# Two stacks of a hybrid model on one core: experts' rows gathered straight from the tokens, one set of squares for two norms, and modulation chunks in the mixers

### What is the reference?

```python
def rmsnorm(x, g):
    return x * lax.rsqrt(jnp.mean(x * x, axis=-1, keepdims=True) + EPS) * g

def hierarchical_moe(h, ...):            # t: 256 tokens x 1024
    g_idx = jnp.argmax(t @ w_grp + b_grp, axis=-1)          # one of 4 groups for each token
    top_logit, top_idx = lax.top_k(in_grp, 2)               # two of that group's 8 experts
    weights = jax.nn.softmax(top_logit, axis=-1) * p_grp
    ...
    hid = jax.nn.silu(einsum('td,edf->tef', t, w_gate)) * einsum('td,edf->tef', t, w_up)
    y = y + einsum('tef,efd->td', hid * combine[:, sl, None], w_down)

def first_block(x, c, ...):
    c_act = jax.nn.silu(c)
    for layer in range(2):
        mod = c_act @ w_ada[layer] + b_ada[layer]            # six parts of 1024
        sh_mix, sc_mix, g_mix, sh_ffn, sc_ffn, g_ffn = jnp.split(mod[:, None, :], 6, axis=-1)
        h = rmsnorm(x, norm_mix_g[layer]) * (1.0 + sc_mix) + sh_mix
        x = x + g_mix * token_mixer(h, ...)
        h = rmsnorm(x, norm_ffn_g[layer]) * (1.0 + sc_ffn) + sh_ffn
        x = x + g_ffn * hierarchical_moe(h, ...)
    return rmsnorm(x, final_norm_g)

def second_block(x, ...):
    ...                                                      # its own c_2 and modulations
    h = rmsnorm_2(x, norm_g[0, 0]) * (1.0 + sc_m) + sh_m     # the first thing done with x
```

### What was edited?

Each token now knows its two slots within its group's experts (`token_slot`), and VectorE makes a selection matrix for four experts at a time directly over all 256 tokens (`picked`), so that the gather multiplies the tokens' rows `h_tok` in two halves of 128 tokens; the step that collected a group's rows is gone. An expert has 48 slots in place of 64 (the operand still reads 64 columns at steps of 48). If an expert had more tokens than slots, the kernel would take its other branch, which computes all experts densely, as it did with 64. The group's pick and the weights' turning stand later. The final norm of the first block and the first norm of the second block take their scales from one set of squares, with weights g² + eps and with eps² in place of eps; x itself is scaled with the final norm later. Of the modulation chunks, ten of a layer's span are computed in each mixer in place of eight, two in place of four in each experts' stage, and the order of the weight stream follows that.

```diff
-EXPERT_SLOTS = 64
+EXPERT_SLOTS, EXPERT_STEP = 48, 64
+HALF_SLOTS = 4 * EXPERT_SLOTS
+GATHERED = HALF_SLOTS + EXPERT_STEP - EXPERT_SLOTS
...
-MOE_ADA = (0, 4, 8, 12)
+MOE_ADA = (4, 8)
...
-        beside = {("in", l, "bc"): 4, ("in", l, "tok"): 5, ("in", l, "rg"): 6, ("in", l, "z1"): 7, ("out", l, 1): 8,
-                  ("gate_up", l, 0, 0): 9, ("gate_up", l, 0, 1): 10, ("gate_up", l, 0, 2): 11}
+        beside = {("in", l, "bc"): 4, ("in", l, "tok"): 5, ("in", l, "hg"): 6, ("in", l, "z0"): 7, ("out", l, 0): 8,
+                  ("out", l, 1): 9, ("gate_up", l, 0, 0): 10, ("gate_up", l, 0, 1): 11, ("gate_up", l, 0, 2): 12,
+                  ("gate_up", l, 1, 0): 13}
...
             if key in beside:
-                out.append(("ada", l, beside[key]))
...
-                out.append(("ada", 1, i) if l == 0 else ("ada_2", 0, i))
+                i = beside[key]
+                out.append(("ada", l, i) if i < 12 else after(l, i - 12))
+            elif key in [("gate_up", l, p, 1) for p in MOE_ADA]:
+                out.append(after(l, 2 + MOE_ADA.index(key[2])))
...
-        self.pick2, self.w_pick, self.w_tmp = take(N_SLOTS), take(N_SLOTS), take(N_SLOTS)
+        self.pick2, self.token_slot = take(2, 2, HALF_SLOTS), take(N_GROUPS, 2, 2)
...
-                def group_rows(g, c, bank):
-                    for b in range(2):
-                        ins = pe.matmul(bank[:, :], mo.pick[:, b, g * P:(g + 1) * P], mo.h_tok[:, b, 512 * c:512 * (c + 1)],
-                                        start=(b == 0), stop=(b == 1))
-                    ins.then_inc(*PE.tick(("group_rows", l, g, c)))
-
                 def gather(g, half, i, bank):
 
-                    pe.wait_ge(*at("pick2", l, g))
-                    pe.wait_ge(*at("h_group", l, g, i // 2))
+                    pe.wait_ge(*at("pick2", l, g, half))
                     for j in range(2):
                         k = 2 * i + j
-                        ins = pe.matmul(bank[:, j * T:(j + 1) * T], mo.h_group[:, k * P:(k + 1) * P],
-                                        mo.pick2[:, half * T:(half + 1) * T], start=True, stop=True)
+                        for b in range(2):
+                            ins = pe.matmul(bank[:, j * T:j * T + HALF_SLOTS], mo.h_tok[:, b, k * P:(k + 1) * P],
+                                            mo.pick2[:, half, b, :], start=(b == 0), stop=(b == 1))
...
                     if p % PAIRS == 0:
                         if g:
                             pe.wait_ge(*at("gathered", l, g, 0, 3))
-                        turn_weights(g)
-                        yield
-                        pe.wait_ge(*at("w_pick_t", l, g))
                         gather(g, 1, 0, misc)
                         yield
                         pe.wait_ge(*at("gathered", l, g, 1, 0))
                         gather(g, 1, 1, misc)
                         yield
-                    elif p % PAIRS == 1:
                         pe.wait_ge(*at("gathered", l, g, 1, 1))
                         gather(g, 1, 2, misc)
                         yield
-                        pe.wait_ge(*at("gathered", l, g, 1, 2))
+                        if g == 0:
+                            pe.wait_ge(*at("gathered", l, 0, 1, 2))
+                            pe.wait_ge(*at("pick", l))
+                            send(0, misc)
+                            yield
+                    elif p % PAIRS == 1:
+                        pe.wait_ge(*at("gathered", l, g, 1, 2)) if g else pe.wait_ge(*at("sent_copy", l, 0))
                         gather(g, 1, 3, misc)
                         yield
+                        pe.wait_ge(*at("gathered", l, g, 1, 3))
+                        turn_weights(g)
+                        yield
                         if g < 2:
-                            pe.wait_ge(*at("gathered", l, g, 1, 3))
+                            pe.wait_ge(*at("w_pick_t", l, g))
                             turn_pick(g)
                             yield
-                    elif p % PAIRS == 2:
-                        pe.wait_ge(*at("pick_t", l, g)) if g < 2 else pe.wait_ge(*at("gathered", l, g, 1, 3))
-                        if g + 1 < N_GROUPS:
-                            send(g + 1, misc)
-                            yield
-                            pe.wait_ge(*at("sent_copy", l, g + 1))
-                            group_rows(g + 1, 0, misc)
-                            yield
-                            pe.wait_ge(*at("h_group", l, g + 1, 0))
-                            group_rows(g + 1, 1, misc)
-                            yield
-                            pe.wait_ge(*at("h_group", l, g + 1, 1))
-                    elif g + 1 < N_GROUPS:
+                    elif p % PAIRS == 2 and g + 1 < N_GROUPS:
+                        pe.wait_ge(*at("pick_t", l, g)) if g < 2 else pe.wait_ge(*at("w_pick_t", l, g))
+                        send(g + 1, misc)
+                        yield
+                    elif p % PAIRS == 3 and g + 1 < N_GROUPS:
+                        pe.wait_ge(*at("sent_copy", l, g + 1))
                         gather(g + 1, 0, 0, misc)
...
-                            rows = q * P + 64 * j
-                            ins = pe.matmul(bank[64 * j:64 * j + 64, :], mo.gath[:, half, k, rows:rows + 64],
+                            rows = (2 * q + j) * EXPERT_SLOTS
+                            ins = pe.matmul(bank[64 * j:64 * j + 64, :], mo.gath[:, half, k, rows:rows + EXPERT_STEP],
...
+                def twice_normed():
+
+
+                    pe.wait_ge(*at("final_weights"))
+                    for k in range(KT):
+                        pe.wait_ge(*at("sq", norm, k))
+                        ins = pe.matmul(banks[3][:, 0:T], final[:, k:k + 1].broadcast_to([P, P]), squares[:, k, :],
+                                        start=(k == 0), stop=(k == KT - 1))
+                    ins.then_inc(*PE.tick(("ms", norm + 1, KT - 1)))
+
...
+                    if l == DEPTH - 1:
+                        twice_normed()
+                    mean_square(norm, range(KT), banks[5 if l == DEPTH - 1 else 2])
 
...
-            mean_square(5, range(KT), banks[7])
...
+                later = iter([(i, parts) for i in range(6, 14) for parts in ((0, 1), (2, 3))])
+
+                def more(n=1):
+                    for _ in range(n):
+                        chunk(*next(later))
...
                 gmat(1)
-                chunk(6, (0, 1))
+                more()
                 decayed(0)
+                more()
...
-                chunk(10, (2, 3))
+                more(2)
...
-                chunk(11)
+                more(2)
...
+                    if g in (1, 2):
+                        more()
...
+            def picked(l, g, half):
+
+                if g:
+                    vec.wait_ge(*at("gather", l, g - 1, half, 3))
+                numbers = col("slot_no", half * 4 * EXPERT_STEP, 4 * EXPERT_STEP)
+                numbers = numbers.rearrange("p (e n) -> p e n", n=EXPERT_STEP)[:, :, 0:EXPERT_SLOTS]
+                for b in range(2):
+                    rows = mo.pick2[:, half, b, :].rearrange("p (e n) -> p e n", n=EXPERT_SLOTS)
+                    ts(rows, numbers, mo.token_slot[:, g, b, 0:1], None, ALU.is_equal, None)
+                    stt(rows, numbers, mo.token_slot[:, g, b, 1:2], rows, ALU.is_equal, ALU.add,
+                        *[("pick2", l, g, half)] * b)
...
-                def sent(g, bank):
+                def sent(g):
 
                     vec.wait_ge(*at("sent", l, g))
-                    copy(mo.sent, bank[:, 0:4], ("sent_copy", l, g))
-                    ts(mo.pick2, slots, mo.sent[:, 0:1], None, ALU.is_equal, None)
-                    stt(mo.pick2, slots, mo.sent[:, 1:2], mo.pick2, ALU.is_equal, ALU.add, ("pick2", l, g))
+                    copy(mo.sent, misc[:, 0:4], ("sent_copy", l, g))
...
-                sent(0, banks[5])
-                h_group(0, 1)
+                        ada(12 * (l + 1) + 2 + MOE_ADA.index(p), parts)
+
+                picked(l, 0, 1)
                 gathered(0, 0, 1, banks[1])
                 gathered(0, 0, 3, banks[3])
-                weigh()
-                weighed(0)
+                tt(mo.rank[:, :, :], mo.rank[:, :, :], mo.eq4[:, :, :], ALU.mult)
+                reduce(mo.slot[:, :, :], mo.rank[:, :, :], ALU.add)
+                for b in range(2):
+                    ts(mo.pick[:, b, :], slots, mo.slot[:, b, :], None, ALU.is_equal, None, *[("pick", l)] * b)
...
                     if p % PAIRS == 0:
+                        gathered(g, 1, 1, misc)
+                        if g == 0:
+                            sent(0)
+                            weigh()
+                            weighed(0)
+                    elif p % PAIRS == 1:
+                        if p > 1:
+                            y_group((p - 2) // PAIRS)
+                        gathered(g, 1, 3, misc)
                         vec.wait_ge(*at("w_turned", l, g))
```

(134 more changed lines are left out.)

9 lines of the change are left out of this document (removed).

### Where does the old version spend its time?

The page is one execution under the profiler, slowest core; times in us unless marked ns, Lnnn a source line. Parts: engine busy times, 40 slices in busy tenths (PEclk is TensorE's granted clock), DMA queues, the critical chain, the costliest instruction groups (busy, mean ns, idle before and its releaser), DMA issues. The chain is left out here.

```text
span 1745.4 us, 18889 instructions
## 1 busy us (share of the span) xinstructions
PE 1653.6 (95%) x7420; PEld 1132.2 (65%) x7420; DVE 758.8 (43%) x1458; ACT 428.6 (25%) x690; POOL 20.4 (1%) x23
## 2 busy tenths in 40 slices
PE   3999899999989998999999899999998999899997
PEld 3767743333367676333334688788886778788886
DVE  7766533233147674332331366576632541333301
ACT  4234211111042332111110462322202223322211
POOL 0100000000001000000000000000000000000000
PEclk9999899999999998999999999999999999999999
DMA  9647469999951673799999238577673223233340
GB/s 407 251 187 322 190 250 409 420 422 420 422 196 64 243 311 145 309 407 420 422 420 424 109 142 341 235 296 311 266 308 145 97 97 145 97 145 145 105 160 24
DMA packets 54527, 446.30 MB, mean 256 GB/s; under 512 B 6304, under 2 KB 6304, under 8 KB 6944
## 3 DMA queue, kind: packets, MB, share of 16 engines
q1 hardware_dynamic: 54432, 445.00, 63.3%
HBM read 443.93 MB, written 1.05 MB: 255 GB/s over the span
## 5 line engine op out<-in xcount | busy, mean ns | idle before, releaser
L442 PE MATMUL bank<-normed,weight_ring 128*128 128x256 f32 x1728 | 380.7, 384 | 18.4 <-ACT normed L1856 18.4
L442 PEld LDWEIGHTS bank<-normed,weight_ring 128*128 128x128 f32 x1728 | 332.5, 193 | 66.5 <-DVE normed L1208 20.3
L1245 DVE SCALAR_TENSOR_TENSOR weight_ring<-weight_ring,parameter_table 128x1024 f32<-128x1024 f32 x192 | 237.1, 1279 | 26.7 <-DMA weight_ring<-weights 26.7
L812 PE MATMUL bank<-weight_ring,arena 128*64 128x512 f32 x1024 | 244.3, 601 | 1.7 <-DVE arena L1216 1.7
L1216 DVE COPY arena<-bank 128x512 f32<-128x512 f32 (+3 forms) x136 | 78.8, 580 | 328.9 <-PE bank L735 102.2
L1856 ACT ACTIVATE arena<-bank,parameter_table 128x256 f32<-128x256 f32 (+1 forms) x182 | 101.5, 557 | 414.7 <-PE bank L442 211.3
L1208 DVE SCALAR_TENSOR_TENSOR arena<-bank,parameter_table,arena 128x255 f32<-128x255 f32 (+2 forms) x236 | 113.7, 482 | 185.5 <-ACT arena L1856 179.0
L1860 ACT ACTIVATE arena<-bank 128x512 f32<-128x512 f32 x120 | 71.6, 597 | 435.0 <-PE bank L735 136.1
L514 PE MATMUL bank<-normed,weight_ring 128*128 128x256 f32 (+1 forms) x672 | 154.2, 384 | 0.0
L1165 PE MATMUL bank<-arena,weight_ring 128*128 128x256 f32 x704 | 154.2, 379 | 0.0
L812 PEld LDWEIGHTS bank<-weight_ring,arena 128*64 128x64 f32 x1024 | 65.7, 136 | 128.6 <-issue 128.5
(11 more groups left out here) (156 smaller groups left out, 1381.4 us busy)
## 6 DMA issues: line engine op xcount, KB each, us to landing
weight_ring<-weights SPq DMA_DIRECT2D x310, 1024.0 KB, 10.0
weight_ring<-weights SPq DMA_DIRECT2D x43, 2048.0 KB, 9.2
weight_ring<-weights SPq DMA_DIRECT2D x16, 1408.0 KB, 6.2
parameter_table<-table SPq DMA_DIRECT2D x1, 3679.0 KB, 33.5
residual<-x_t SPq DMA_DIRECT2D x1, 1024.0 KB, 14.1
y_t<-residual SPq DMA_DIRECT2D x4, 256.0 KB, 2.1
parameter_table<-table SPq DMA_DIRECT2D x1, 727.5 KB, 4.1
weight_ring<-weights SPq DMA_DIRECT2D x2, 32.0 KB, 25.5
```

Of the source, the lines that this page charges most:

```text
L442: ins = pe.matmul(bank[0:width, (m - m0) * T:(m - m0 + 1) * T], w[:, k, m * P:m * P + width], rhs[:, k, :], start=start, stop=(k == nk - 1 ...
L812: ins = pe.matmul(bank[64 * j:64 * j + 64, :], mo.gath[:, half, k, rows:rows + 64], wv[:, 2 * kk + j, :], start=(k == 0), stop=(k == KT - 1))
L1245: vec.scalar_tensor_tensor(out=w, in0=w, scalar=col("one"), in1=row, op0=ALU.mult, op1=ALU.mult, accum_out=mods[:, 4 * j + m:4 * j + m + 1 ...
```

### How fast was the old version?

| | before |
|---|---|
| time, median of 3 runs | 1751.95 us |
| the profiled execution's own time | 1747.18 us |
| its span | 1745.4 us |
| TensorE matmul busy | 1653.6 us (95%) |
| VectorE busy | 758.8 us (43%) |
| ScalarE busy | 428.6 us (25%) |
| mean granted TensorE clock | 0.979 |
| read from HBM | 443.93 MB, 255 GB/s over the span |

### What did the forecast say?

The prediction took transfers to bound most of the experts' stages, with some slack on TensorE. Chunks 10, norms 8 and experts' start 3, less 4 for the mixers, gave 17 us gained: 1735 us, range 1722 to 1748.

### Did it help?

Run time stayed within half a per cent, up by 0.33%.

| | before | after |
|---|---|---|
| time, median of 7 runs | 1753.09 us (1749.85 to 1757.45) | 1758.95 us (1756.81 to 1760.32) |
| the profiled execution's own time | 1747.18 us | 1757.43 us |
| its span | 1745.4 us | 1755.6 us |
| mean granted TensorE clock | 0.979 | 0.974 |

The kernel became slower: the ratio of after to before is 1.0033, with a 95% interval of 1.002 to 1.0047. The profiled executions lie 10.2 us apart, the medians 5.9 us.

The account below looks back on a forecast made before the run.

Parts of the forecast that it names:

- The step that failed: Experts' stages: transfers set the pace over most of them, 421 GB/s at DMA share 1.01; TensorE has some slack.
- Fewer bytes in the stage: Experts' stages: the full stretch loses one modulation chunk of 2.1 MB, 5 us for each layer, 10 us in all.
- The two norms: Between the two blocks: one set of squares takes a round of 8.2 us off the chain, 8 us gained.
- The experts' start: Group's rows and selection go, first gather grows by half: 1.5 us gained for each layer, 3 us in all.
- The gather's work inside the stage: Experts' stages, after the start: the forecast's sum has no term for the gather there.
- The mixers: Each mixer: two more VectorE chunks, partly in gaps; later transfers cost 2 us for each layer, 4 us in all.
- The sum: Whole kernel: 10 + 8 + 3 - 4 = 17 us gained, giving 1735 us.

### Why was the prediction wrong?

I forecast 1735 us, and the kernel took 1758.95 us. The main cause is that the new gather made the experts' stages 5.5 and 6.8 us longer, on the engine that sets their pace, and most of it is a wait that the new order of TensorE's small work made. The turning of the experts' weights now stands right behind the matmuls that spread a pair's result over its group's rows, and needs a bank that VectorE frees with a copy; ahead of that copy stands another, as it did before, that has to wait for the same spread. So TensorE stood idle for 1.45 to 1.80 us in three groups of each layer. With these two copies exchanged and nothing else, the stages fell from 269.47 and 269.82 us to 264.47 us each, and the kernel took 1744.82 us, a ratio to the kernel before of 0.9957 in place of 1.0033.

**The step that failed: that transfers set the pace of the experts' stages and TensorE has slack.** I read 421 GB/s at a full DMA share as the limit, and set aside that TensorE was shown busy for 80.00 of 80 us because its ends are modelled. In truth TensorE had no slack, and the stage's length was its own, 262.00 us; the transfers only just kept up with it. With the modulation chunks moved alone the stages went from 263.93 and 262.98 us to 262.00 us in both layers, and the transfers' rate fell with no gap in TensorE. With half of the gather's matmuls left out, the transfers unchanged, the changed kernel's stages fell to about 255.7 us, and only there the transfers held TensorE back.

The reading of the transfers was not far off, and that hid the mistake. Four pairs' weights, 24 pieces of 1,024 KB, and one chunk are 64.8 us at 421 GB/s, an estimate; TensorE took 64.0 to 64.8 us for the same four pairs. Of two limits that stand level, taking one away gives only the distance to the other, and a full queue doesn't say how far that is. What says it is TensorE's own order: its groups of matmuls start where the last one ends, and the pairs kept the distances of 17.0, 17.0, 15.4 and 15.4 or 14.6 us in both layers when a chunk was taken from the transfers.

The Trainium skill, in "Perfetto Trace Analysis", section "Identifying the Most-Contended Engine", says that "matmul busy % (`TensorMatrix` occupancy) is not a good measure of how close you are to roofline" and points to the arithmetic done against the peak and to the busy share of the weight loads instead. Here the weight loads were busy for 36.62 of 100 us in the second layer's experts of the kernel before, which by that measure would leave much room; the runs show that there was none, since TensorE set the pace at a matmul share of 100%. The sentence speaks of the distance from the peak, and doesn't answer which engine to relieve here.

**Fewer bytes in the stage, 10 us forecast.** The step counted one chunk of 5.0 us for each layer at the transfers' rate. The chunks moved alone gave 1.9 and 1.0 us: the last pair got 1.2 and 0.2 us shorter, and the first 0.8 us, which VectorE's first chunk had left.

**The two norms, 8 us forecast.** Right in its mechanism and nearly in its size: the step from the last scatter to the second block's first matmul fell from 20.42 to 13.24 us, 7.2 us, and stayed so in every run that had one set of squares (13.24 to 13.37 us).

**The experts' start, 3 us forecast.** Nothing was gained: from the routing to the first gate-and-up it took 27.59 and 28.20 us, for 27.06 and 27.05 before. That it got worse isn't shown. The same code took 27.51 and 26.88 us in the execution with the copies exchanged, and the old gather 27.05 to 28.96 us in the two runs that kept it. I took half again of the first gather's 3.62 us and a cold start; the gather took 7.38 and 7.97 us, begun at a granted clock of 0.50. It also starts later after its indices, with TensorE idle for 4.61 us, because ten small VectorE operations after the overflow flag and the four that build the selection now stand ahead of it (2.45 us and five operations before).

**The gather's work inside the stage, left out of the sum.** Collecting a group's rows and gathering from them take 4 matmuls of 512 columns and 16 of 256, that is 6,144 columns a group; gathering straight from two halves of the tokens takes 32 of 192, also 6,144. The change removes a step but no columns, and TensorE showed it: a steady group takes 64.5 or 63.7 us with the exchanged copies and 64.8 or 64.0 with the old gather. What remains is the place of the work. The rows of the first group had been collected before the stage's first matmul, and half of its gather, in either form, lies in the stage: there the first pair takes 3.4 us more, and the three steady groups give 0.3 us each back, 2.47 us a layer in all. The wait for the copy is the other 5.00 and 5.35 us. The forecast put both at nothing without a reason.

**The mixers, 4 us of cost forecast.** The two more chunks cost next to nothing: the second layer's mixer took 170.12 us for 170.54, and 169.27 to 171.57 in the other executions with ten chunks, and the routing of the first layer began 0.7 us later. In the changed kernel the pieces had landed, and the gaps of VectorE held them: between the residual's parts it still waited 0.91 and 0.71 us for TensorE after two added instructions each.

**The sum.** Chunks 2.9 us and norms 7.2 us are gained, the gather loses 7.47 and 7.82 us in the stages (269.47 and 269.82 against 262.00), the starts 1.7 and the mixers 0.3 us: a loss of 7.2 us. Together with 3.1 us of the second block this is the 10.2 us between the profiled executions; the medians lie 5.9 us apart. The parts of the starts and of the second block are within what executions of the same code differ by. That every part but the gather is a gain was run, too: with the old gather and the rest of the change the kernel took 1737.19 us, a ratio of 0.9923 (0.9894 to 0.9952). That this is near the forecast 1735 us is luck: 2.9 of its 10 us for the chunks came, and 3.5 us lie in the second block.

### What carries over to other kernels?

Where an engine and the transfers are both shown full, don't take either for the limit: here one was worth 2.9 us where 10 were forecast, since the other stood level. The pace tells more: distances between rounds that stay the same to a tenth of a microsecond when bytes are taken from the transfers, as here with the chunks moved, are the engine's own, and its work has to be counted in columns before and after. When small work is moved between the rounds of such an engine, check for each copy that frees a bank what stands ahead of it on the copying engine; a copy that itself waits for the busy engine, placed first, stopped that engine here once in three of four groups, for 1.45 to 1.80 us. And a change of several parts is best priced by one run with the suspected part put back: here one part turned a gain of 0.8% into a loss of 0.3%.

### What did the runs show of the hardware that was not expected?

The second block, whose code differs by one rescaling of x off the chain, took 755.5, 757.5, 759.0, 759.5, 762.1 and 762.3 us in the six profiled executions. The time that the block spent at a granted clock of 0.50 goes with it, in the same order: 18.4, 23.2, 26.7, 30.2, 37.0 and 37.0 us. It shows at the norms. The same two stretches of 18 us from the sum of a norm on, one ahead of the first feed-forward's matmuls and one ahead of the second layer's mixer (busy times, columns as in the stretches above), first of the kernel before:

```profile
1092.00:1110.00 18.00, 15.57 (x63) 12.74 (x64) 9.00 (x18) 9.68 (x17) 0.00 (x0) 0.91 0.72 306
1335.00:1353.00 18.00, 15.41 (x54) 8.81 (x54) 8.20 (x17) 7.44 (x14) 0.00 (x0) 0.91 0.13 56
```

and of the changed kernel:

```profile
1097.00:1115.00 18.00, 15.26 (x49) 12.32 (x50) 7.92 (x15) 8.88 (x16) 0.00 (x0) 0.74 0.78 329
1343.00:1361.00 18.00, 15.56 (x45) 9.26 (x46) 8.06 (x17) 7.29 (x14) 0.00 (x0) 0.75 0.12 53
```

In both TensorE was idle for 3.44 and 2.31 us at the first of them and for 3.31 and 2.31 us at the other, but the mean granted clock was 0.91 in one execution and 0.74 or 0.75 in the other; full speed is 1.00, 2.4 GHz. So after the same idle gaps the same code spent more time at the lower clock in one execution than in another, and with it the block's time differed by up to 6.8 us, as much as the change's whole effect; stages cut at the engine's own matmuls are the safer comparison. What makes the clock fall in one and less in the other was not tried.
